# A layer of a hybrid decoder on 8 cores: the output's four stores of 32 partitions against two stores of 64

## The chip, the cores and the metric

The kernel runs on the 8 cores of one Trainium2 chip, as one program with other data for each core. Each core computes 32 of the 256 tokens. The metric is the device time of the slowest core in microseconds (us). Nothing is exchanged between the cores.

## The reference, cut to what matters

One layer, 256 tokens of width 1024, all in float32:

```python
h = x
h = h + concat(rmsnorm(o_a), rmsnorm(o_b)) @ w_out      # two head groups of attention
h = h + memory_cross_attention(rmsnorm(h), rmsnorm(mem), ...)
h = h + peer_ffn(rmsnorm(h), w_q_peer, sub_keys, u, v)   # 8 heads x 16 experts of 16384 for each token
return h                                                 # (1, 256, 1024)
```

In the last sub-layer each token picks 128 experts; for each one the rows of `u` and `v` are fetched, the dot product with `u` goes through a GELU and a gate, and weighs the row of `v`. The sum over the experts, added to `h`, is the output.

## The kernel before, in words

A core owns 32 tokens (`OWN`), and `REP` = `QUADS` = 128 / 32 = 4. The 128 partitions hold pairs of a token and a quarter: partition 32 q + t belongs to token t. The program has three parts in time: the mixing of the two head groups and the memory attention (weights stream in through SP's queue, 31 loads of 1 MB at L370); the choice of the experts (`choose`, L1403); and the stage of the experts.

In the stage of the experts GpSimd fetches, column by column (32 columns, `COLS`), one row of `u` and `v` for each of the 128 partitions with an indirect DMA (L447, and L454 for the last four columns, where `u` and `v` come apart). Four transfers at most are in flight (`IN_FLIGHT`). VectorE takes the dot products (L1445) and spreads the weights (L1453, L1455), ScalarE the GELU (L1062), and TensorE sums the `v` rows into bank 5 of PSUM (L797): four matmuls a column, one for each quarter of the 1024 output columns. Quarter q of the output row of token t so ends on partition 32 q + t, 256 floats wide (`FQ`).

The end is this. VectorE waits for the last matmul (`v_used`, L1478), adds `h_quarters` to the bank and writes `out_rows`, 128 x 256 floats, on all 128 partitions at once (L1479); its semaphore is `out_ready`. `out_rows` is a part of the tile `mem_rows`, and the trace calls it by that name. SP and ScalarE's queue both wait for `out_ready`. SP then issues the stores of the quarters 0 and 2 (L389), ScalarE's queue those of the quarters 1 and 3 (L1073). Each store takes 32 partitions of 1 KB and writes them to a block of 32 rows by 256 columns in DRAM, whose rows lie 4 KB apart, so that each partition is a contiguous run of 1 KB. All four increment the semaphore `stored` by 16, and both engines wait for 64 (L390, L1074). After that the block of the engines ends with a common exchange of semaphores; its instructions have the line L131.

No other instruction of the program stands behind the stores, and all else that SP or ScalarE had to do is done by then. The loads of x (L372), of the small columns (L374), of `mem` (L380) and of the flags (L381) are issued by SP at the start. The load of `mem` is the one transfer of the program whose DRAM side is written with a dimension more: `mem.rearrange("(t p) n -> p t n", p=P)`, with the 128 rows of p outermost.

Of the kernel before, what the change touches and what calls it, by code (L numbers as in the profile page):

```python
# [29 lines left out]
OWN = SEQ // CORES  # L30
REP = P // OWN

QUADS = P // OWN
# [96 lines left out]
def hybrid_layer(nc, x, mem, weights, keys, cols, flags, uv_rows, out):  # L130
    with ExitStack() as ctx:  # L131
# [3 lines left out]
        def sem(name):  # L135
            return ctx.enter_context(nc.semaphore(name))
# [34 lines left out]
        FQ = D // QUADS  # L171
        h_quarters, out_rows = mem_rows[:, 1, 0:FQ], mem_rows[:, 1, FQ:2 * FQ]
# [92 lines left out]
        def bank(b, n=1):  # L265
# [49 lines left out]
        v_half_done = [sem(f"v_half_done{i}") for i in range(HALVED)]  # L315
        dots_done, gelu_done, spread_ready, v_used = (
            sem("dots_done"), sem("gelu_done"), sem("spread_ready"), sem("v_used"))
        out_ready, stored, quartered = sem("out_ready"), sem("stored"), sem("quartered")
        dve_step, act_step, pool_step = sem("dve_step"), sem("act_step"), sem("pool_step")

# [43 lines left out]
        @block.sync  # L364
        def _(sp):
            def load_weights(first, last):
                for n in range(first, last):
                    if n >= WSLOTS:
                        sp.wait_ge(w_used, n - WSLOTS + 1)
                    sp.dma_start(ring[n % WSLOTS], weights[n]).then_inc(w_loaded[n % WSLOTS], 16)  # L370

            sp.dma_start(x_rows[:, 0, :], x[0:P]).then_inc(loaded_x[0], 16)  # L372
            sp.dma_start(x_rows[:, 1, :], x[P:SEQ]).then_inc(loaded_x[1], 16)
            sp.dma_start(gain[:], cols).then_inc(loaded_small, 16)  # L374

            first_parts = weights[0].rearrange("(a r) (b n) -> a (r b) n", a=2, b=2)
            sp.dma_start(ring[0][:, 0:FIRST], first_parts[0]).then_inc(first_loaded, 16)
            sp.dma_start(ring[0][:, FIRST:], first_parts[1]).then_inc(w_loaded[0], 16)
            load_weights(1, PLACE[Q_A, 0])
            sp.dma_start(mem_rows[:], mem.rearrange("(t p) n -> p t n", p=P)).then_inc(loaded_mem, 16)  # L380
            sp.dma_start(flag_bytes[:], flags).then_inc(loaded_const, 16)  # L381
            load_weights(PLACE[Q_A, 0], PLACE[Q_MEM, 0])

            sp.wait_ge(a_scores, 1)
            sp.dma_start(key_room, keys).then_inc(keys_loaded, 16)
            load_weights(PLACE[Q_MEM, 0], NW)
            sp.wait_ge(out_ready, 1)
            for q in range(0, QUADS, 2):
                sp.dma_start(out[:, q * FQ:(q + 1) * FQ], out_rows[q * OWN:(q + 1) * OWN, :]).then_inc(stored, 16)  # L389
            sp.wait_ge(stored, 16 * QUADS)  # L390

        @block.gpsimd
        def _(pool):
# [408 lines left out]
        def _(act):  # L802
# [266 lines left out]
            for m in range(BETWEEN, len(SPANS)):  # L1069
                gelu(m)  # L1070
            act.wait_ge(out_ready, 1)
            for q in range(1, QUADS, 2):
                act.dma_start(out[:, q * FQ:(q + 1) * FQ], out_rows[q * OWN:(q + 1) * OWN, :]).then_inc(stored, 16)  # L1073
            act.wait_ge(stored, 16 * QUADS)  # L1074

        @block.vector
        def _(dve):
# [466 lines left out]
```

## Time and profile before

| what | us |
|---|---|
| three timed executions | 225.26, 227.95, 236.02 |
| their median | 227.95 |
| the profiled execution, its own time | 224.9 |
| its span, first to last instruction, on the slowest core (core 7) | 223.1 |
| spans of the eight cores in it | 219.4 to 223.1 |
| time outside of the span (224.9 - 223.1) | 1.8 |

Durations in the text come from the profiled execution, core 7 where no other is named, so sums are made against 224.9. The three timed executions lie 5% apart, from 225.26 to 236.02. A packet is one piece that a DMA engine moves; the share of a queue is the time of its packets over 16 engines times the stretch.

### The profile page before, as it was taken

The page shows a single profiled execution, that of the slowest core. Times are in us where ns is not written, and L with a number is a line of the kernel's source. Part 1 is how long each engine was busy: PE and PEld are TensorE (multiplying, and loading weights), DVE is VectorE, ACT ScalarE, POOL GpSimd, SP SyncE. Part 2 cuts the span into 40 slices and gives each one's busy share as a digit, 9 for nine tenths or more (in the row PEclk, how much of TensorE's full clock was granted, in tenths as well). Part 3 has the DMA queues.
Part 4 walks back from the last instruction along what each step waited for, and adds up shares of the span by engine and source line. Part 5 has one row for each costly group of instructions (what it writes and reads, how often), then busy time and mean ns, then how long its engine had stood idle before and what let it go on. Part 6 is the DMA issues. An engine that isn't in the chain of part 4 may idle for free.

```text
span 223.1 us, 3908 instructions; the slowest of 8 cores (219.4 to 223.1 us)
## 1 busy us (share of the span) xinstructions
PE 138.7 (62%) x1528; PEld 101.0 (45%) x1528; DVE 125.3 (56%) x424; ACT 69.4 (31%) x168; POOL 51.1 (23%) x58
## 2 busy tenths in 40 slices
PE   5899999999999997998737106006405032140643
PEld 4799989888867875985523002002102010010210
DVE  0298884588772626322397269998535442445630
ACT  2781498748834532113261611030000000000000
POOL 4000025000000000000073243234434344467300
PEclk9999999999999999999996755555755855555665
DMA  6999999999999999999999999999999999999961
GB/s 157 281 330 320 349 327 335 350 333 325 344 341 329 335 332 333 341 341 328 325 306 308 314 344 344 347 341 338 341 338 344 345 322 360 331 350 301 298 251 32
DMA packets 11139, 70.87 MB, mean 318 GB/s; under 512 B 1264, under 2 KB 1648, under 8 KB 3440
## 3 DMA queue, kind: packets, MB, share of 16 engines
q1 hardware_dynamic: 5840, 37.00, 49.9%
q0 software_dynamic: 5184, 33.56, 44.4%
q8 instruction: 12, 0.20, 0.5%
q14 instruction: 7, 0.06, 0.1%
q10 hardware_dynamic: 96, 0.07, 0.1%
HBM read 70.48 MB, written 0.13 MB: 317 GB/s over the span
## 4 chain that ended last, share of the span: by engine, by line
DMA 37%; PE 34%; DVE 16%; ACT 5%; issue 4%; POOL 2%; POOLq 1%; SPq 0%; DVEq 0%; ACTq 0%
DMA room<-uv_rows,expert_i 28%; PE ps L471 8%; DMA room<-uv_rows,halved_i 5%; PE ps L532 5%; PE ps L592 3%; DMA x_rows<-x 3%; PE ps L483 3%; DVE room L1445 3%; PE ps L562 2%; DVE junk L1392 2%; PE ps L544 2%; PE ps L585 2%; ACT w_hi L864 2%; PE ps L720 2%; POOL room L454 1%
## 5 line engine op out<-in xcount | busy, mean ns | idle before, releaser
L797 PE MATMUL ps<-room,k_memt 128*32 128x256 f32 x256 | 28.3, 604 | 67.7 <-DVE k_memt L1455 62.5
L1445 DVE SCALAR_TENSOR_TENSOR room<-room,mem_rows 128x1024 f32<-128x1024 f32 x32 | 38.8, 1224 | 36.0 <-DMA room<-uv_rows,expert_i 33.3
L797 PEld LDWEIGHTS ps<-room,k_memt 128*32 128x32 f32 x256 | 10.2, 157 | 85.2 <-DVE k_memt L1455 68.8
L447 POOL DMA_INDIRECT room<-uv_rows,expert_i x28 | 34.2, 1223 | 48.5 <-DMA room<-uv_rows,expert_i 39.3
L1062 ACT ACTIVATE acts<-dots,root_of 128x4 f32<-128x4 f32 (+1 forms) x9 | 2.7, 298 | 72.3 <-DVE room L1445 72.3
L345 POOL TENSOR_TENSOR stage<-stage 128x4 f32<-128x4 f32 x1 | 0.2, 199 | 74.5 <-DVE stage L1375 74.5
L562 PE MATMUL ps<-room,turned 128*32 128x256 f32 x192 | 13.0, 421 | 5.2 <-DMA room<-weights 5.0
L1116 DVE TENSOR_TENSOR ring_lo<-room,w_hi 128x2048 fp32r<-128x2048 f32 x6 | 13.7, 2288 | 3.8 <-ACT w_hi L864 3.8
L483 PE MATMUL ps<-stage,x_rows 128*128 128x256 f32 x64 | 14.2, 381 | 0.0
L592 PE MATMUL ps<-ident 128*128 128x128 f32 x74 | 12.1, 324 | 1.7 <-POOL ident L402 1.7
L483 PEld LDWEIGHTS ps<-stage,x_rows 128*128 128x128 f32 x64 | 12.1, 190 | 2.0 <-issue 0.4
L592 PEld LDWEIGHTS ps<-ident 128*128 128x128 f32 x74 | 11.4, 238 | 2.1 <-POOL ident L402 1.7
L562 PEld LDWEIGHTS ps<-room,turned 128*32 128x32 f32 x192 | 6.8, 118 | 9.8 <-issue 6.4
L454 POOL DMA_INDIRECT room<-uv_rows,halved_i x8 | 9.9, 1237 | 4.4 <-PE ps L797 2.0
L864 ACT ACTIVATE w_hi<-room 128x2048 fp32r<-128x2048 f32 x5 | 9.6, 1915 | 2.6 <-DMA room<-weights 2.6
L1122 DVE SCALAR_TENSOR_TENSOR x_lo<-ps,gain,x_hi 128x128 fp32r<-128x128 f32 x16 | 4.4, 343 | 9.9 <-ACT x_hi L869 9.9
L419 POOL TENSOR_SCALAR const<-flag_bytes 128x512 f32<-128x512 uint8 x1 | 1.7, 1749 | 28.3 <-DMA flag_bytes<-flags 28.3
L843 ACT ACTIVATE room<-ps,gain 128x256 f32<-128x256 f32 x16 | 6.6, 470 | 3.3 <-PE ps L483 3.3
L1392 DVE SCALAR_TENSOR_TENSOR junk<-const,stage 128x54 f32<-128x54 f32 (+1 forms) x31 | 6.2, 253 | 0.1
L544 PE MATMUL ps<-room,turned 128*32 128x128 f32 x192 | 5.9, 274 | 0.6 <-DVE turned L1311 0.6
L544 PEld LDWEIGHTS ps<-room,turned 128*32 128x32 f32 x192 | 5.1, 110 | 1.3 <-DVE turned L1311 0.8
L1122 DVE SCALAR_TENSOR_TENSOR m_lo<-ps,gain,m_hi 128x128 fp32r<-128x128 f32 x16 | 4.3, 344 | 2.2 <-ACT m_hi L869 2.2
(221 smaller groups left out, 255.8 us busy)
## 6 DMA issues: line engine op xcount, KB each, us to landing
room<-weights SPq DMA_DIRECT2D x31, 1024.0 KB, 15.2
x_rows<-x SPq DMA_DIRECT2D x2, 512.0 KB, 6.1
room<-weights SPq DMA_DIRECT2D x2, 512.0 KB, 8.8
mem_rows<-mem SPq DMA_DIRECT2D x1, 1024.0 KB, 23.9
stage<-keys SPq DMA_DIRECT2D x1, 1024.0 KB, 10.0
room<-uv_rows,expert_i POOLq DMA_INDIRECT x28, 11.4
flag_bytes<-flags SPq DMA_DIRECT2D x1, 128.0 KB, 24.3
room<-uv_rows,halved_i POOLq DMA_INDIRECT x8, 11.8
```

Of the source, the lines that this page charges most:

```text
L447: pool.indirect_dma_start(out=place, out_offset=None, in_=uv_rows, in_offset=bass.IndirectOffsetOnAxis(ap=expert_i[:, j // TOPK, j % TOPK: ...
L454: pool.indirect_dma_start(out=place[:, w * D:(w + 1) * D], out_offset=None, in_=halves, in_offset=bass.IndirectOffsetOnAxis(ap=halved_i[:, ...
L471: ins = pe.matmul(bank(b + t), x_[:, 4 * a + k, t * P:(t + 1) * P], w[:, k, :], start=(a == 0 and k == 0 and m == 0), stop=(a == 1 and k = ...
L483: ins = pe.matmul(ps[:, b, k % 2 * SEQ:][:, 0:SEQ], x_rows[:, s, k * P:(k + 1) * P], weighed[s], start=(s == 0), stop=(s == 1))
L532: ins = pe.matmul(ps[:, b + c // 2, (c % 2) * SEQ:][:, 0:SEQ], w[:, k, c * P:(c + 1) * P], x_[:, 4 * a + k, :], start=(a == 0 and c % 2 == ...
L544: ins = pe.matmul(ps[c * OWN:(c + 1) * OWN, b, 0:P], turned[:, 4 * a + k, :], raw_of(n)[:, k, c * P:(c + 1) * P], start=(first and k == 0) ...
L562: ins = pe.matmul(ps[c * OWN:(c + 1) * OWN, b, 0:2 * P].rearrange("p (u n) -> p u n", u=2), turned[:, 4 * a + k, :], both[:, :, k, c * P:( ...
L592: pe.matmul(ps[:, b, 0:P], ident[:], ident[:], start=True, stop=True)
L797: ins = pe.matmul(ps[q * OWN:(q + 1) * OWN, 5, 0:FQ], spread[:, j, :], gathered[j % GSLOTS][:, D + q * FQ:][:, 0:FQ], start=(j == 0), stop ...
L864: act.activation(hi_of(n), raw_of(n), ACT.Copy).then_inc(w_hi_ready, 1)
L1116: dve.tensor_tensor(lo_of(n), raw_of(n), hi_of(n).bitcast(F32), ALU.subtract).then_inc(w_lo_ready, 1)
L1445: dve.scalar_tensor_tensor(row, row, 1.0, x_rep, ALU.mult, ALU.mult, accum_out=dots[:, j:j + 1]).then_inc(dots_done, 1)
```

## The change

The output tensor gets a second view, `out_quarters`, with the quarter as the first of three dimensions: shape 4 x 32 x 256, steps 256, 1024 and 1 elements. SP stores the quarters 0 and 1 from partitions 0 to 63 with one DMA, ScalarE's queue the quarters 2 and 3 from partitions 64 to 127 with one DMA. The source is written as 64 partitions by 256, the destination as 2 x 32 x 256. The bytes and their places are the same. Two DMAs increment `stored` by 16 each, and both engines wait for 32.

```diff
@@ -315,6 +315,7 @@
+        out_quarters = out.rearrange("t (q n) -> q t n", q=QUADS)
         out_ready, stored, quartered = sem("out_ready"), sem("stored"), sem("quartered")
@@ -385,9 +386,8 @@
             sp.wait_ge(out_ready, 1)
-            for q in range(0, QUADS, 2):
-                sp.dma_start(out[:, q * FQ:(q + 1) * FQ], out_rows[q * OWN:(q + 1) * OWN, :]).then_inc(stored, 16)
-            sp.wait_ge(stored, 16 * QUADS)
+            sp.dma_start(out_quarters[0:2], out_rows[0:2 * OWN, :]).then_inc(stored, 16)
+            sp.wait_ge(stored, 32)
@@ -1069,9 +1069,8 @@
             act.wait_ge(out_ready, 1)
-            for q in range(1, QUADS, 2):
-                act.dma_start(out[:, q * FQ:(q + 1) * FQ], out_rows[q * OWN:(q + 1) * OWN, :]).then_inc(stored, 16)
-            act.wait_ge(stored, 16 * QUADS)
+            act.dma_start(out_quarters[2:4], out_rows[2 * OWN:4 * OWN, :]).then_inc(stored, 16)
+            act.wait_ge(stored, 32)
```

## Rows read from the trace of the kernel before

**Rows 1.** The page: head, slices of DMA and GB/s, the chain by engine.

```profile
span 223.1 us, 3908 instructions; the slowest of 8 cores (219.4 to 223.1 us)
...
DMA  6999999999999999999999999999999999999961
GB/s 157 281 330 320 349 327 335 350 333 325 344 341 329 335 332 333 341 341 328 325 306 308 314 344 344 347 341 338 341 338 344 345 322 360 331 350 301 298 251 32
...
DMA 37%; PE 34%; DVE 16%; ACT 5%; issue 4%; POOL 2%; POOLq 1%; SPq 0%; DVEq 0%; ACTq 0%
```

**Rows 2.** The chain that ended last, its end: start us, us, what.

```profile
206.71 11.80 DMA room<-uv_rows,halved_i
...
218.64 1.11 PE ps L797 x8
...
219.85 0.42 DVE mem_rows L1479
```

**Rows 3.** The timeline's end: start us, us, engine line op.

```profile
219.85 0.42 DVE L1479 TENSOR_TENSOR mem_rows<-mem_rows,ps 128x256 f32<-128x256 f32 x1 [4.32 <-PE ps L797]
220.30 0.83 SPq L389 DMA_DIRECT2D out<-mem_rows  x2
220.30 1.21 ACTq L1073 DMA_DIRECT2D out<-mem_rows  x2
```

**Rows 4.** Instructions on the output tensor: issue ns min/median/max, starts, landings.

```profile
L389 SPq DMA_DIRECT2D out<-mem_rows x2: 362/389/416, 220.3 to 220.7; - x2
L1073 ACTq DMA_DIRECT2D out<-mem_rows x2: 394/588/783, 220.3 to 220.7; - x2
...
DMA to landing us min/median/max: 1.5/1.7/2.0
```

**Rows 5.** Instructions of line L131, the end of the block.

```profile
L131 SPq COMPARE_BRANCH  x1: 33/33/33, 222.7 to 222.7; - x1
...
L131 SPq EVENT_SEMAPHORE  x1: 17/17/17, 223.0 to 223.0; - x1
```

**Rows 6.** DMA from 220.3 to 223.1 us: slices, packets, queues.

```profile
DMA  0000000040005567441654104542000000020000
...
DMA packets 194, 0.15 MB, mean 53 GB/s; under 512 B 64, under 2 KB 192, under 8 KB 192
...
q1 hardware_dynamic: 96, 0.07, 8.9%
q10 hardware_dynamic: 96, 0.07, 8.8%
```

**Rows 7.** Windows: stretch, us, busy of PE, PEld, DVE, ACT, POOL, PEclk, DMA share, GB/s.

```profile
220.30:221.00 0.70, 0.00 (x0) 0.00 (x0) 0.00 (x0) 0.00 (x0) 0.00 (x0) 0.50 0.04 12
221.00:222.30 1.30, 0.00 (x0) 0.00 (x0) 0.00 (x0) 0.00 (x0) 0.00 (x0) 0.50 0.38 101
222.30:223.10 0.80, 0.00 (x0) 0.00 (x0) 0.00 (x0) 0.00 (x0) 0.00 (x0) 0.50 0.02 10
```

**Rows 8.** DMA queues over the whole span: packets, MB, share of 16 engines.

```profile
q1 hardware_dynamic: 5840, 37.00, 49.9%
q10 hardware_dynamic: 96, 0.07, 0.1%
```

**Rows 9.** Issues of SP by line: ns min/median/max, first and last start.

```profile
L370 SPq DMA_DIRECT2D room<-weights x31: 327/328/2608, 3.3 to 102.2; - x31
L380 SPq DMA_DIRECT2D mem_rows<-mem x1: 757/757/757, 7.2 to 7.2; - x1
L381 SPq DMA_DIRECT2D flag_bytes<-flags x1: 798/798/798, 8.0 to 8.0; - x1
```

**Rows 10.** Two other cores, 2 and 3: issues, landings and the end.

```profile
219.01 0.83 SPq L389 DMA_DIRECT2D out<-mem_rows  x2
219.01 0.87 ACTq L1073 DMA_DIRECT2D out<-mem_rows  x2
...
L131 SPq EVENT_SEMAPHORE  x1: 17/17/17, 222.2 to 222.2; - x1
...
217.24 1.19 ACTq L1073 DMA_DIRECT2D out<-mem_rows  x2
...
L131 SPq EVENT_SEMAPHORE  x1: 17/17/17, 220.0 to 220.0; - x1
```

## The prediction, written before the run

> **What bounds the kernel now.** I read the page first, from the top. Its head says that the slowest core spans 223.1 us, and its slices that the DMA engines are nine tenths busy or more in 37 of 40 slices, at some 300 to 350 GB/s [rows 1]. The chain by engine agrees in kind: DMA holds 37% of it, TensorE 34%, VectorE 16%, and the DMA queues of SP and ScalarE 0% [rows 1]. The kernel as a whole is therefore a stream of transfers, and the output is no part of that: it is 0.13 MB of 70.9 MB, and it can't start before everything else is done.
>
> So I read the end by itself. The chain's last pieces are a fetch of the last columns (11.80 us, to 218.5), eight matmuls (1.11 us) and the final addition on VectorE (0.42 us, from 219.85, so to 220.27) [rows 2]. At 220.30 both queues start to issue [rows 3]. From there nothing computes, and the tail has four parts:
> - Issue and way to the first packet: 220.30 to about 221.0. The window 220.30 to 221.00 has a DMA share of 0.04, and the next one 0.38 [rows 7]. In the slices of 0.07 us the one busy mark before that is the instruction packet; the stores begin at the twelfth slice, 220.3 + 11 x 0.07 = 221.07 [rows 6].
> - Movement: 221.0 to 222.3, 1.3 us [rows 7], with the last busy slice before the gap at 220.3 + 28 x 0.07 = 222.26 [rows 6].
> - Last packet to the last count of the semaphore and SP's next instruction: to 222.7 [rows 5].
> - The closing exchange: 222.7 to 223.0, and the end at 223.1 [rows 5].
>
> The tail is 223.1 - 220.3 = 2.8 us, and all of it is on the path that sets the end. Cores 2 and 3 have 222.2 - 219.0 = 3.2 and 220.0 - 217.2 = 2.8 us [rows 10]. The whole change lies in this tail, 1.2% of the time, and no cover is there: what it costs or gives back shows in full. A measurement of this kernel can tell about 2% from no change, which is 4.6 us, more than the whole tail.
>
> **The change part by part.** Removed: one issue on each queue. The issues take 362 and 416 ns on SP, 394 and 783 ns on ScalarE's queue [rows 4]. The second issue starts 0.4 us after the first [rows 4], so the packets of the second store start some 0.4 us later than they could; on ScalarE the longer issue can make it up to 0.8 us. If the movement were otherwise the same, one issue would give back about 0.4 us, and not more than 0.8.
>
> The waits change from 64 to 32 counts. Nobody is queued behind them but the block's end, and both sets of counts come with the last packet. I cost them at nothing: there is no work that could be held up by them, so there is no cover to lose either.
>
> The view `out_quarters` is computed when the program is built and has no instruction.
>
> Changed: how the pieces are laid over the engines. This is the term that decides. First what stays: 128 partitions of 1 KB go out as 128 pieces of 1 KB, since a quarter of a row is contiguous and the next one is 4 KB further. The tail has 192 small packets under 2 KB, of which 64 are under 512 B, so 128 data packets and 64 semaphore packets [rows 6]. 64 over four stores is 16 for each store: each of today's stores is split over 16 engines, with 32 / 16 = 2 partitions on each. Now the split: today both sides of a store are a pattern of 32 rows by 256, and the 32 rows are shared out. In the changed kernel the DRAM side is 2 x 32 x 256, and its outermost dimension is the quarter, of size 2. If the shares are cut along the outermost dimension, there are two of them, with 32 pieces of 1 KB each, on two engines, and 14 stand idle. The rows of `mem` don't speak against it: there too a dimension was added, but the 128 rows of p stayed outermost (front, L380). No row of this trace has a transfer with a small outermost dimension, so this step is an inference from the code.
>
> The Trainium skill, page "DMA: Bandwidth & Descriptors", section "Why a DMA increments its semaphore by 16 and not by 1", states the cut: the number of engines is the largest one up to 16 that divides the size of the slowest dimension that isn't 1 on both sides. By it today's stores have 16, with which the 16 semaphore packets of each [rows 6] agree, and the changed ones 2. The section "Rules for kernel authors" of the same page has two rules that pull apart here: to coalesce small transfers into one, which would give back the 0.4 us, and never to lead with a dimension under 16. The same section on the semaphore has it that a queue of this kind takes the lowest-numbered engines; no row here shows which engines a queue takes.
>
> Price of a piece. The two queues' packets took 8.9% and 8.8% of 16 engines in 2.8 us [rows 6], together 0.177 x 16 x 2.8 = 7.9 us. Over all 192 packets that is 41 ns each, which is the lower end for a data packet; over the 128 data packets alone 62 ns, the upper end, since the small ones take something. Another row for a busy engine: SP's queue over the whole span moved 37.00 MB with 49.9% of 16 x 223.1 us [rows 8], 1781 us, so 48 ns for each KB in large packets under load. I take 55 ns, midway between 48 and 62: the 48 is from packets of 6.3 KB on average (37.00 MB over 5840), so it has next to nothing of what a packet may cost by itself, and the 62 has all of the small packets' time in it.
>
> Both queues issue at 220.30 and both have two shares. If both take the same two engines, each engine has 2 x 32 = 64 pieces to move, one after another: 64 x 55 ns = 3.5 us, in place of the 1.3 us in which the pieces go out today. Ends: 64 x 41 = 2.6 us and 64 x 62 = 4.0 us. The start stays at 221.0: one issue precedes the first packet before and after. I cost the issue itself the same as the first one today, about 0.4 us; the nearest rows are 327 ns for a load of 128 partitions and 757 and 798 ns for the two slowest of the early ones, which stand in a full queue [rows 9]. So its end is 0.4 us more or 0.1 us less. The stretch after the last packet, 0.8 us [rows 7], I leave as it is: it is for one last count and the closing exchange, and fewer counts (4 in place of 64) can't make the last one earlier than its data.
>
> Sum against the profiled execution: 224.9 + (3.5 - 1.3) = 224.9 + 2.2 = 227.1 us. The term that went (the second issue) is inside of the 1.3 us and must not be taken off again. With the ends: 224.9 + (2.6 - 1.3) - 0.1 = 226.1, and 224.9 + (4.0 - 1.3) + 0.4 = 228.0.
>
> The profiled execution stands 3.05 us under the median shown. The executions at hand are 224.9, 225.26, 227.95 and 236.02; the mean of the lower three is 226.0. I put the forecast at 226.0 + 2.2 = 228.2 us, rounded up to 228.3 for the far one.
>
> **The rivals.**
>
> A. All 16 engines carry the stores (it ends on the other side: not slower). The mechanism: before the instruction is made, both patterns are brought to a common form whose outermost dimension is the 32 rows, or the engines are shared out by partitions of the source, which has 64. For it: the source side has 64 partitions and all earlier stores were split by 16 [rows 6]. Against it: the two sides have to be walked in the same order, quarter by quarter, and a reordering would take a step over partitions inside. Price: the second issue goes, 0.4 us back, at most 0.8. Time 226.0 - 0.4 = 225.6 us. It decides if each changed store shows 16 small packets instead of 2.
>
> B. Two engines for each queue, but different ones. Each engine moves 32 pieces, 32 x 55 = 1.8 us in place of 1.3: + 0.5 us, 226.5. For it: nothing in the trace; against it: today both queues use all 16, so neither has engines of its own [rows 6].
>
> C. Slower by over 2%: each store falls onto one engine, or two engines without any overlap of a piece with the next. One engine has 128 x 55 = 7.0 us, 7.0 - 1.3 = + 5.7 us, 231.7. On two engines it would take 64 pieces of 93 ns or more to reach + 4.6 us (1.3 + 4.6 = 5.9 us, over 64), half above my upper end. For it: a piece is written to DRAM, and only 62 ns with many engines at work bounds it; against: 128 pieces on 16 engines in 1.3 us.
>
> D. The change is not seen at all, since which core ends last and how long the fetches before take moves more than the tail does: the cores' spans are 219.4 to 223.1 us in one execution [rows 1]. That alters no mechanism; it widens the range.
>
> **How the numbers follow.** The forecast (two engines, the same for both queues) 0.78; A 0.12; B 0.04; C 0.06. Faster by over 2% has no mechanism in a tail of 2.8 us, of which 0.8 at most can go; I leave 0.02 for executions that scatter. Slower by over 2% takes C and the same 0.02: 0.08. The rest, 0.90, is within 2%. The range: low end from rival A, 225.6, less 0.6 for the scatter of the lower executions, 225.0. High end: 227.95 with the upper end of the sum, + 3.1, is 231.05; I go to 232.5 to reach C's 231.7 and a part of the scatter toward 236.02.
>
> **What would show each step right or wrong.** In the changed kernel's tail: two issues and not four, each some 0.4 us; small packets 4 and not 64, so 66 packets on q10 in place of 96 (80 would be rival A); the DMA share between the first and the last piece near 2/16 = 0.13 and not 0.38; that stretch about 3.5 us long (2.6 to 4.0); landings 4 to 5 us after the issue in place of 1.5 to 2.0; and the tail from the end of the addition to the end of the span near 5.0 us and not 2.8. A stretch of some 1.8 us at the share of 4/16 would be rival B, one at 1/16 rival C. Everything ahead of 220 us should be unchanged but for scatter. The prediction is wrong if the tail is under 4 us or over 6.5.

## The result, and the profile after

The changed kernel's median is 229.28 us over 21 executions, that of the kernel before 227.95 us over as many. Ten of the 21 executions of each kernel were in a slower state, at 236.0 to 240.8 us, and the comparison leaves them out. The ratio of the others is 1.0111, with a 95% interval of 1.0078 to 1.0144. Each of the two medians is the highest of the eleven executions that are left, so they lie only 1.3 us apart; the means of the eleven, 225.8 and 228.3 us, lie 2.5 us apart. So the change costs 1.1%, some 2.5 us, and it is within the 2% called no change in the forecast's chances. Its profiled execution took 228.13 us, with a span of 226.2 us on core 5.

The page of the changed kernel, its head and the rows of two DMA queues, which answer to [rows 1, 8]:

```profile
span 226.2 us, 3906 instructions; the slowest of 8 cores (222.1 to 226.2 us)
...
q1 hardware_dynamic: 5810, 37.00, 49.2%
...
q10 hardware_dynamic: 66, 0.07, 0.1%
```

Two instructions fewer, and 30 packets fewer on each of the queues q1 and q10, with the same bytes (5840 and 96 before): 66 packets are 64 pieces of 1 KB and 2 counts of a semaphore. Each store is cut in two. A share of a store is, from here on, the part of it that one DMA engine moves; the small packets count the shares. (The DMA share in the views is another thing, the busy part of all 16 engines.)

The instructions on the output tensor (ns min/median/max, first and last start) and the last one of the block's end, core 5, which answer to [rows 4, 5]:

```profile
L389 SPq DMA_DIRECT2D out<-mem_rows x1: 665/665/665, 220.4 to 220.4; - x1
L1072 ACTq DMA_DIRECT2D out<-mem_rows x1: 1122/1122/1122, 220.4 to 220.4; - x1
...
L131 SPq EVENT_SEMAPHORE  x1: 17/17/17, 226.2 to 226.2; - x1
```

DMA from 220.4 to 226.2 us in slices of 0.145 us, then packets and queues, against [rows 6]:

```profile
DMA  0000200001101111120011111111111100000000
...
DMA packets 133, 0.14 MB, mean 24 GB/s; under 512 B 4, under 2 KB 132, under 8 KB 132
...
q1 hardware_dynamic: 66, 0.07, 4.5%
q10 hardware_dynamic: 66, 0.07, 3.2%
```

And the window of the plateau (stretch, us, busy of PE, PEld, DVE, ACT, POOL, clock, DMA share, GB/s), against [rows 7]:

```profile
221.50:225.10 3.60, 0.00 (x0) 0.00 (x0) 0.00 (x0) 0.00 (x0) 0.00 (x0) 0.50 0.12 36
```

The slices show a low, long plateau (the single mark ahead of it, in slice 4, is an instruction packet; slices are counted from 0). Before, the pieces went out in 1.3 us at a share of 0.38. Now they need 3.6 us at 0.12, and two engines of 16 that never rest would be 0.125. The queues' packets took (4.5% + 3.2%) x 16 x 5.8 us = 7.1 us, so 56 ns for each of 128 pieces, and 3.6 us on each of two engines. That is a mean. The times of packets overlap in places: slice 17 has 2 tenths, more than two engines have to give, and the two slices after it have under half a tenth.

Three stretches of the plateau tell more (221.6 to 222.8, 223.5 to 224.3, 224.5 to 225.1 us, core 5):

```profile
DMA packets 34, 0.03 MB, mean 29 GB/s; under 512 B 0, under 2 KB 34, under 8 KB 34
...
DMA packets 39, 0.04 MB, mean 49 GB/s; under 512 B 1, under 2 KB 39, under 8 KB 39
q1 hardware_dynamic: 20, 0.02, 6.9%
q10 hardware_dynamic: 19, 0.02, 6.8%
...
DMA packets 28, 0.03 MB, mean 46 GB/s; under 512 B 1, under 2 KB 28, under 8 KB 28
```

In the first stretch all packets are q1's, in the second both queues move pieces, in the third all packets are q10's. Two queues together go no faster (49 GB/s) than one alone (46 GB/s), which is what two engines in common look like; with two engines each, the second stretch would have twice the rate of the third. (The cores 0, 2, 4 and 6 don't show this: there q10's first piece comes only 3.3 us after its issue, when q1 is nearly done. Their movement is 3.5 us as well.) At 49 GB/s each of the two engines moves a piece in 42 ns. At the plateau's start it took 70 ns (34 pieces on two engines in 1.2 us). The 56 ns lie between these two paces.

The tail, from the first issue to the end of the span, is 226.2 - 220.4 = 5.8 us and was 2.8. Where the 3.0 us came from, to within the rounding: the first piece moves in slice 9, 9 x 0.145 = 1.3 us after the issue, where it was 0.8 (+ 0.5); movement 3.5 and not 1.2 (+ 2.3); from the last piece to the end 1.1 and not 0.8 (+ 0.3).

The last 0.3 are a matter of the core. DMA of core 2 of the kernel before, from 219.0 to 222.2 us, in slices of 0.08 us:

```profile
DMA  0000000000446873177852040000000000000000
```

Its pieces start in slice 10, at 219.8, and end at about 220.8 (the mark in slice 23 is an instruction packet); the span ends at 222.2, so 1.4 us pass after the last piece. Over the eight cores of before this stretch takes 0.8 us on the cores 3 and 7 and 1.1 to 1.4 us on the six others, and the movement takes 1.2 us on those two and 0.9 to 1.1 on the six. In the changed kernel it is 1.1 us on every core. The whole tail is 2.8 to 3.2 us on the eight cores of before and 5.8 to 5.9 on those of the changed kernel: some 2.9 us more, of which 2.5 are movement and 0.4 the later start, and nothing is left for the end. All before 220 us is as it was: the final addition starts at 219.94 us, before at 219.85.

### The profile page after: what moved, and what is told of

Same layout as the page of the kernel before. It is cut to its first block, busy times and chain, and to the rows that moved or that the text cites. A ratio compares the mean times of both kernels' runs of the same rounds, so it can differ in the third digit from the quotient of the medians.

```text
span 226.2 us, 3906 instructions; the slowest of 8 cores (222.1 to 226.2 us)
## 1 busy us (share of the span) xinstructions
PE 140.4 (62%) x1528; PEld 102.1 (45%) x1528; DVE 125.3 (55%) x424; ACT 69.3 (31%) x168; POOL 50.2 (22%) x58
## 4 chain that ended last, share of the span: by engine, by line
DMA 49%; PE 25%; DVE 6%; issue 6%; ACT 5%; POOL 3%; SPq 2%; POOLq 1%; DVEq 0%; ACTq 0%
DMA room<-uv_rows,expert_i 36%; DMA room<-weights 9%; PE ps L471 8%; DMA room<-uv_rows,halved_i 5%; PE ps L483 3%; PE ps L562 2%; ACT w_hi L864 2%; PE ps L592 2%; POOL room L454 2%; PE ps L720 2%; SPq L371 1%; PE ps L569 1%; PE ps L496 1%; POOLq L131 1%; PE ps L544 1%
## 5 line engine op out<-in xcount | busy, mean ns | idle before, releaser
L797 PE MATMUL ps<-room,k_memt 128*32 128x256 f32 x256 | 29.1, 622 | 65.5 <-DVE k_memt L1454 61.2
L447 POOL DMA_INDIRECT room<-uv_rows,expert_i x28 | 33.1, 1181 | 49.9 <-DMA room<-uv_rows,expert_i 38.6
L562 PE MATMUL ps<-room,turned 128*32 128x256 f32 x192 | 13.6, 433 | 4.9 <-DMA room<-weights 4.7
L592 PE MATMUL ps<-ident 128*128 128x128 f32 x74 | 11.6, 314 | 1.7 <-POOL ident L402 1.7
L592 PEld LDWEIGHTS ps<-ident 128*128 128x128 f32 x74 | 10.9, 229 | 2.1 <-POOL ident L402 1.7
L562 PEld LDWEIGHTS ps<-room,turned 128*32 128x32 f32 x192 | 7.5, 121 | 9.4 <-issue 5.4
L544 PEld LDWEIGHTS ps<-room,turned 128*32 128x32 f32 x192 | 5.1, 110 | 1.3 <-DVE turned L1310 0.8
## 6 DMA issues: line engine op xcount, KB each, us to landing
room<-uv_rows,halved_i POOLq DMA_INDIRECT x8, 11.7
```

Source lines behind the costliest of these rows:

```text
L447: pool.indirect_dma_start(out=place, out_offset=None, in_=uv_rows, in_offset=bass.IndirectOffsetOnAxis(ap=expert_i[:, j // TOPK, j % TOPK: ...
L544: ins = pe.matmul(ps[c * OWN:(c + 1) * OWN, b, 0:P], turned[:, 4 * a + k, :], raw_of(n)[:, k, c * P:(c + 1) * P], start=(first and k == 0) ...
L562: ins = pe.matmul(ps[c * OWN:(c + 1) * OWN, b, 0:2 * P].rearrange("p (u n) -> p u n", u=2), turned[:, 4 * a + k, :], both[:, :, k, c * P:( ...
L592: pe.matmul(ps[:, b, 0:P], ident[:], ident[:], start=True, stop=True)
L797: ins = pe.matmul(ps[q * OWN:(q + 1) * OWN, 5, 0:FQ], spread[:, j, :], gathered[j % GSLOTS][:, D + q * FQ:][:, 0:FQ], start=(j == 0), stop ...
```

## The experiments

All are read by the same ruler: the tail on the slowest core, the packets of the two queues, and the pieces on the busiest engine. The movement is the stretch between the first and the last busy slice of the stores. Only the first experiment was timed often enough for a ratio; of the others, executed one to three times, only the tails and packets are used.

**The same number of stores without the dimension more.**

```diff
-    out = nc.dram_tensor("out", (OWN, D), F32, kind="ExternalOutput").ap()
+    out = nc.dram_tensor("out", (P, D // QUADS), F32, kind="ExternalOutput").ap()
-            sp.dma_start(out_quarters[0:2], out_rows[0:2 * OWN, :]).then_inc(stored, 16)
+            sp.dma_start(out[0:2 * OWN, :], out_rows[0:2 * OWN, :]).then_inc(stored, 16)
-            act.dma_start(out_quarters[2:4], out_rows[2 * OWN:4 * OWN, :]).then_inc(stored, 16)
+            act.dma_start(out[2 * OWN:4 * OWN, :], out_rows[2 * OWN:4 * OWN, :]).then_inc(stored, 16)
```

> The output tensor in DRAM is 128 x 256 (each quarter a block of 32 rows; the host puts the quarters side by side), so a store of 64 partitions has one outer dimension of 64 on both sides and no dimension more. One store on each queue, as in the changed kernel. Theory (the pieces are shared out along the outermost dimension): 16 engines again, 16 small packets on each queue, so 80 packets a queue and not 66; all 128 pieces out in 0.7 to 1.2 us; the tail from the first issue to the end of the span 2.4 to 2.8 us (before 2.8, changed 5.8); time 0.996 to 1.001 of the kernel before. Rival (a store of 64 partitions costs that much more whatever its pattern, in the issue or in the movement): issue near 0.67 us as in the changed kernel, tail over 4 us, time 1.005 or more.

Measured: ratio to the kernel before 1.0021, interval 0.999 to 1.0053. Issues on core 3, the slowest; then DMA from 220.2 to 223.1 us, in slices of 0.0725 us:

```profile
L388 SPq DMA_DIRECT2D out<-mem_rows x1: 532/532/532, 220.2 to 220.2; - x1
```

```profile
DMA  0000000200000004879898520000000000000000
...
q1 hardware_dynamic: 80, 0.07, 10.1%
q10 hardware_dynamic: 80, 0.07, 6.7%
```

80 packets a queue are 64 pieces and 16 counts: 16 shares are back, and with them a high, short plateau. The tail is 223.1 - 220.2 = 2.9 us. So it isn't the 64 partitions of a store that cost the 2.5 us; the rival is out. But the issue that was saved isn't given back either. The movement is down to 0.7 us from 0.9 to 1.2, while the first piece comes 1.1 us after the issue (15 slices) and not 0.8. The end takes 1.1 us, no more than on six cores of the kernel before. Over the eight cores the tail is 2.9 to 3.1 us, against 2.8 to 3.2. The issue of 64 partitions takes 532 ns.

**Half of the change.** SP's store as in the changed kernel, the other queue with two stores of 32.

```diff
-            act.dma_start(out_quarters[2:4], out_rows[2 * OWN:4 * OWN, :]).then_inc(stored, 16)
+            for q in range(2, QUADS):
+                act.dma_start(out[:, q * FQ:(q + 1) * FQ], out_rows[q * OWN:(q + 1) * OWN, :]).then_inc(stored, 16)
```

> Only SP's half of the change: SP stores quarters 0 and 1 with one 2 x 32 x 256 store, the other queue keeps two stores of 32 partitions. Theory (two lowest engines carry all of SP's 64 pieces, the other queue's 64 are spread over 16, 4 on each): SP's queue 66 packets, the other 96; the busiest engines have 36 pieces, 36 x 57 ns = 2.05 us; first packet 1.15 us after the issue and about 1 us after the last, so a tail near 4.2 us, 3.8 to 4.5. Rival (SP's store is slow by itself, whatever the other queue has: 2.75 us from its first to its last packet as in the changed kernel): tail 4.8 to 5.0 us.

The issue on core 5:

```profile
222.13 0.67 SPq L389 DMA_DIRECT2D out<-mem_rows  x1
```

Its queues from 222.1 to 226.4 us:

```profile
q10 hardware_dynamic: 96, 0.07, 5.6%
q1 hardware_dynamic: 66, 0.07, 5.6%
```

The issue starts at 222.13, so the tail is 226.4 - 222.1 = 4.3 us, inside of the theory's 3.8 to 4.5 and under the rival's 4.8. The cost scales with the pieces on the two engines that SP's store uses (36 in place of 64). It was a single execution, but its eight cores agree, with tails of 4.1 to 4.4 us.

**One store of four shares.**

```diff
-            sp.dma_start(out_quarters[0:2], out_rows[0:2 * OWN, :]).then_inc(stored, 16)
+            sp.dma_start(out_quarters, out_rows).then_inc(stored, 16)
```

(and no store on the other queue)

> One store of all 128 partitions on SP, destination 4 x 32 x 256, nothing on the other queue. Theory (outermost dimension 4, so four engines with 32 pieces each): 132 packets on SP's queue, 4 of them small; 32 x 57 ns = 1.8 us of movement at a DMA share near 4/16 = 0.25; tail 3.8 to 4.3 us, 1.5 us or more under the changed kernel's 5.8. Rival (the dimension more or the number of pieces of one issue sets the cost): the issue doubles to 1.3 us and the tail is 5.5 us or more.

Issue on core 3, then DMA from 221.4 to 225.5 us:

```profile
L389 SPq DMA_DIRECT2D out<-mem_rows x1: 682/682/682, 221.4 to 221.4; - x1
```

```profile
DMA  0000000010001212222313222231100000000000
...
DMA packets 133, 0.14 MB, mean 34 GB/s; under 512 B 4, under 2 KB 132, under 8 KB 132
```

Four small packets, so four shares for an outermost dimension of 4. The plateau is twice as high and half as long as that of the changed kernel: 17 slices of 0.1025 us, 1.7 us, against 32 x 57 = 1.8 us. The tail is 225.5 - 221.4 = 4.1 us. One store with twice the pieces is 1.7 us shorter than two stores at once, and its issue is no longer than that of the half as large one (682 ns, 665 ns). So it isn't the number of pieces in one issue that makes the issue or the tail long.

**Both stores from one queue.**

```diff
-            act.dma_start(out_quarters[2:4], out_rows[2 * OWN:4 * OWN, :]).then_inc(stored, 16)
+            sp.dma_start(out_quarters[2:4], out_rows[2 * OWN:4 * OWN, :]).then_inc(stored, 16)
```

> The changed kernel's two stores, both issued by SP one after the other, nothing on the other queue. Theory (all stores of two shares land on the same two engines, whichever queue issues them): 132 packets on SP's queue, 4 small; movement 3.5 us, tail 5.5 to 6.2 us. Rival (the second queue starts its packets 1.2 to 2.0 us late, and this lateness makes a part of the loss): without it the tail falls to 5.2 us or less.

```profile
L389 SPq DMA_DIRECT2D out<-mem_rows x1: 673/673/673, 219.4 to 219.4; - x1
L390 SPq DMA_DIRECT2D out<-mem_rows x1: 519/519/519, 220.1 to 220.1; - x1
```

DMA of the same core 6, from 219.4 to 225.2 us:

```profile
DMA  0000100001100111110111111111111000000000
```

The tail is 225.2 - 219.4 = 5.8 us, as with two queues, and the plateau is the same. The second queue's long issue in the changed kernel (1122 ns) costs nothing by itself, and a second queue gains nothing here. This alone doesn't show that the engines are the same; the rates of the changed kernel's stretches do.

**Few shares without a dimension more.** The stores of the first experiment, cut at partition 62 and not at 64.

```diff
-            sp.dma_start(out[0:2 * OWN, :], out_rows[0:2 * OWN, :]).then_inc(stored, 16)
+            sp.dma_start(out[0:62, :], out_rows[0:62, :]).then_inc(stored, 16)
-            act.dma_start(out[2 * OWN:4 * OWN, :], out_rows[2 * OWN:4 * OWN, :]).then_inc(stored, 16)
+            act.dma_start(out[62:P, :], out_rows[62:P, :]).then_inc(stored, 16)
```

> As e1_flat_two (output tensor of 128 x 256 in DRAM, no dimension more), but SP stores 62 partitions and the other queue 66. Theory (the number of shares is the largest one up to 16 that divides the size of the outermost dimension, whether or not there is a dimension more): SP's store has 2 shares of 31 pieces, so 64 packets on its queue, 2 of them small; the other has 11 shares of 6, so 77 packets, 11 small. The busiest engine has 31 + 6 = 37 pieces, 37 x 57 ns = 2.1 us of movement; tail 3.9 to 4.6 us. Rival (it is the dimension more that confines a store to few engines): 16 small packets or about as many on both queues, and the tail of e1_flat_two, 2.9 us.

The issue on core 7, then DMA from 223.7 to 227.7 us:

```profile
L388 SPq DMA_DIRECT2D out<-mem_rows x1: 332/332/332, 223.7 to 223.7; - x1
```

```profile
DMA  0000002014564311101111111111100000000000
...
q10 hardware_dynamic: 77, 0.07, 5.9%
q1 hardware_dynamic: 64, 0.06, 5.8%
```

Both counts are as expected to the packet: 62 + 2 and 66 + 11. The slices show the two stores one over the other, eleven engines first, and then two engines at 1 for the rest. The tail is 227.7 - 223.7 = 4.0 us, 1.1 us over that of the cut at 64. The queues' packets took 11.7% x 16 x 4.0 = 7.5 us, 58 ns a piece. From slice 8 to slice 28 it is 21 x 0.1 = 2.1 us. That is 37 pieces of 58 ns (2.1 us), while 31 would take 1.8 us, so it agrees with eleven engines of the one store that include both of the other. It doesn't prove it, since the pace within one tail varies (42 to 70 ns in the changed kernel).

**One store, all partitions, no dimension more.**

```diff
-            sp.dma_start(out[0:2 * OWN, :], out_rows[0:2 * OWN, :]).then_inc(stored, 16)
+            sp.dma_start(out, out_rows).then_inc(stored, 16)
```

(and no store on the other queue)

> As e1_flat_two, but one store of all 128 partitions on SP, no dimension more. Theory (a wider store pays for the issue it saves with a later first packet, which grows with the partitions of the issue): 144 packets, 16 small, on SP's queue; issue 0.53 to 0.9 us; first packet 1.1 us or more after the start of the issue, 8 pieces an engine, some 0.5 to 1.0 us of movement; tail 2.7 to 3.2 us. Rival (the first packet's delay is fixed and only the number of issues counts): issue under 0.4 us and a tail of 2.5 us or less.

Core 3, the issue, then DMA from 223.6 to 226.7 us:

```profile
L388 SPq DMA_DIRECT2D out<-mem_rows x1: 347/347/347, 223.6 to 223.6; - x1
```

```profile
DMA  0000000000078999320110000000000000000000
...
q1 hardware_dynamic: 144, 0.13, 13.2%
```

Here the theory missed in its first half: the issue takes 347 ns, and the first piece moves some 0.8 us after it (in slice 10 or 11 of 0.0775 us), as early as with 32 partitions. A delay that grows with the partitions of a store isn't what held the first experiment back. The rival missed as well: the tail is 226.7 - 223.6 = 3.1 us and not 2.5 or less. The last pieces straggle, and 1.2 us pass from the last one to the end. Over the eight cores the tail is 2.8 to 3.1 us, again no other than before.

**Pieces of half the size.** Only the first half of each quarter is stored, the other half of the output is left out.

```diff
-            sp.dma_start(out_quarters[0:2], out_rows[0:2 * OWN, :]).then_inc(stored, 16)
+            sp.dma_start(out_quarters[0:2, :, 0:FQ // 2], out_rows[0:2 * OWN, 0:FQ // 2]).then_inc(stored, 16)
```

(and the same on the other queue)

> The changed kernel, but only the first 128 of the 256 columns of each quarter are stored: the same 64 pieces on two engines, each of 512 B instead of 1 KB; the other half of the output is not written. If a piece costs by its bytes (48 ns for a KB as in the large loads, 9 ns fixed): 33 ns a piece, 2.1 us of movement, tail 4.3 to 4.8 us. If a piece costs the same whatever its size: 55 ns, 3.5 us of movement, tail 5.7 to 5.9 us. In between by what share of the 55 ns is fixed.

Core 7, queues from 225.0 to 229.0 us:

```profile
q1 hardware_dynamic: 66, 0.03, 3.0%
q10 hardware_dynamic: 66, 0.03, 2.9%
```

The packets took 5.9% x 16 x 4.0 = 3.8 us, 29 ns each, and the tail is 229.0 - 225.0 = 4.0 us. 56 ns for 1 KB and 29 ns for 512 B leave 2 to 3 ns that don't go by bytes. A piece costs by its bytes, some 54 ns for a KB on one engine in the mean of this tail; the expectation (33 ns, 4.3 us or more) had the fixed part too large.

**Many shares with a dimension more.** The four stores of before, each 32 x 2 x 128 on both sides.

```diff
+        out_halves = out.rearrange("t (h q n) -> q t h n", h=2, q=QUADS)
+        row_halves = out_rows.rearrange("p (h n) -> p h n", h=2)
-                sp.dma_start(out[:, q * FQ:(q + 1) * FQ], out_rows[q * OWN:(q + 1) * OWN, :]).then_inc(stored, 16)
+                sp.dma_start(out_halves[q], row_halves[q * OWN:(q + 1) * OWN]).then_inc(stored, 16)
```

(and the same on the other queue)

> The four stores of 32 partitions of the kernel before, with a dimension more that stands inside: each store is 32 x 2 x 128 on both sides (the two halves of a quarter go 512 columns apart in DRAM, and the host puts the columns back in order). Theory (only the size of the outermost dimension counts, here 32): 16 shares for each store; each queue has 2 x (64 pieces of 512 B + 16 small) = 160 packets, 32 small; movement of 256 pieces of 29 ns on 16 engines, 1.0 to 1.6 us; tail 2.8 to 3.6 us. Rival (a dimension more confines a store to few engines): under 16 small packets a queue and a tail over 4 us. Besides: if the dimension more is what makes the changed kernel's issue 0.67 us long, these issues take 0.6 us or more each instead of 0.36.

Core 1, issues, then DMA from 223.9 to 226.9 us:

```profile
L391 SPq DMA_DIRECT2D out<-mem_rows x2: 582/632/683, 223.7 to 224.4; - x2
L1075 ACTq DMA_DIRECT2D out<-mem_rows x2: 687/712/737, 223.7 to 224.4; - x2
```

```profile
DMA  0000200000000026696310047885209000000000
...
q1 hardware_dynamic: 160, 0.07, 9.3%
```

160 packets, 32 of them small: a dimension more leaves all 16 shares if it isn't the outermost. The tail is 226.9 - 223.7 = 3.2 us. What the dimension does cost is the issue: 582 to 737 ns each, where two-dimensional ones of the same 32 partitions take 362 to 416 ns on SP. The first piece moves at 223.9 + 14 x 0.075 = 224.95, 1.3 us after the first issue (223.69), as in the changed kernel. So the third dimension alone, in a store of 32 partitions, is enough for the 0.5 us at the start of the changed kernel's tail. That the 64 partitions have no part in it isn't shown: the flat pair of 64 starts 0.3 us late without such a dimension. And the length of an issue hangs on its place too: the second store of the changed kernel's form took 519 ns where the first took 673 (both stores from one queue).

**An outermost dimension that is prime.**

```diff
-                act.dma_start(out[:, q * FQ:(q + 1) * FQ], out_rows[q * OWN:(q + 1) * OWN, :]).then_inc(stored, 16)
+            act.dma_start(out[0:OWN - 1, 3 * FQ:], out_rows[3 * OWN:4 * OWN - 1, :]).then_inc(stored, 16)
+            act.dma_start(out[:, FQ:2 * FQ], out_rows[OWN:2 * OWN, :]).then_inc(stored, 16)
+            act.dma_start(out[OWN - 1:OWN, 3 * FQ:], out_rows[4 * OWN - 1:4 * OWN, :]).then_inc(stored, 16)
```

> The kernel before, with the last quarter's store cut into one of 31 rows, which goes first on its queue, and one of 1 row, which goes last; no dimension more. Theory (shares divide the size of the outermost dimension, and 31 is prime): the 31 rows go on one engine, so that queue has 31 + 1, 32 + 16 and 1 + 1 packets, 82 in all, 18 of them small; the busiest engine has 31 + 3 x 2 + 1 = 38 pieces, 38 x 57 ns = 2.2 us of movement; tail 3.8 to 4.5 us. Rival (the engines are always shared as evenly as they can be): about 96 or more packets and a tail of 2.8 to 3.3 us.

The first issues on core 3:

```profile
223.92 0.82 SPq L389 DMA_DIRECT2D out<-mem_rows  x2
```

Its packets from 223.7 to 227.8 us:

```profile
DMA packets 180, 0.15 MB, mean 36 GB/s; under 512 B 50, under 2 KB 178, under 8 KB 178
...
q1 hardware_dynamic: 96, 0.07, 6.8%
q10 hardware_dynamic: 82, 0.07, 5.3%
```

82 packets on that queue, and 50 small ones in all, 32 of them of the two untouched stores: 18, as expected. The tail is 227.8 - 223.92 = 3.9 us. One row less in one store of four, stored by itself instead, costs more than 1 us of tail.

The runs side by side; "pieces" are those on the busiest engine by the rule of shares, with 1 KB each but where it is said:

| kernel | shares of its stores | pieces | tail, us |
|---|---|---|---|
| before | 16, 16, 16, 16 | 8 | 2.8 |
| changed | 2, 2 | 64 | 5.8 |
| flat, two | 16, 16 | 8 | 2.9 |
| half changed | 2, 16, 16 | 36 | 4.3 |
| one of four shares | 4 | 32 | 4.1 |
| both on SP | 2, 2 | 64 | 5.8 |
| flat, 62 and 66 | 2, 11 | 37 | 4.0 |
| flat, one | 16 | 8 | 3.1 |
| half pieces | 2, 2 | 64 of 512 B | 4.0 |
| dimension inside | 16 x 4 | 16 of 512 B | 3.2 |
| 31 rows | 16, 16, 1, 16, 1 | 38 | 3.9 |

The kernel before varies from 2.8 to 3.2 us over its cores, so the flat pair and the flat single store can't be told from it by their tails, and the flat pair not by its time either. None beats it.

## Why the prediction was right, and where its steps missed

The forecast was 2.2 us more and the measurement is some 2.5 us (1.0111 of 226 us), with 229.28 us inside of the range of 225.0 to 232.5. That the forecast of 228.3 us meets the mean of the eleven executions to the tenth is luck: its base of 226.0 was 0.2 too high and its rise 0.3 too small.

- **The cut along the outermost dimension** was an inference from the code, and it is shown. The small packets count the shares: 2, 4, 1, 2 and 11, and 16, for outermost dimensions of 2, 4, 31, 62 and 66, and 32 or 64. It doesn't matter whether a dimension more is there. The stores of 31 and 62 rows settle that it is the size of the outermost dimension. The rule of the Trainium skill, page "DMA: Bandwidth & Descriptors", section "Why a DMA increments its semaphore by 16 and not by 1", that the number is the largest one up to 16 that divides both sides' slowest dimension, agrees with each of these counts.
- **The same two engines for both queues.** Both queues together move 49 GB/s and one alone 46 GB/s, and the movement is 3.5 us and not 1.8. So rival B is out. That these are the lowest-numbered ones, as the same section has it, no row here shows, since packets are not listed by engine.
- **55 ns a piece, 64 pieces, 3.5 us.** Measured 56 ns and 3.5 us. The term that decided was right in kind and in size. The size was in part luck: it is the mean of two paces, 70 ns at the plateau's start and 42 ns in its second half, and the text took one price for all pieces, midway between bounds of 48 and 62.
- **1.3 us of movement before.** By the slices of [rows 6] the stores begin at the thirteenth slice (221.14 us) and not at the twelfth, and the movement is 1.1 to 1.2 us. This term was some 0.1 us too large, and on six cores of the eight it would have been 0.9 to 1.1.
- **The start stays where it is, and so does the end.** The first half of this step missed. The issue takes 665 ns on SP and not 362, and the first piece moves 0.4 to 0.5 us later; the text had 0.4 us as the end of its bounds and took nothing. A third dimension alone gives both. The end is 1.1 us on all cores, 0.3 us over core 7 of before and no more than its six usual cores have; the 0.8 us that the text kept was that of an unusual core. The tail was forecast near 5.0 us and is 5.8. In the whole time that difference isn't seen: 2.2 us would be a ratio of 1.0097 and 3.0 us one of 1.0133, and both are in the interval.
- **One issue saved gives back 0.4 us** was said of rival A. The flat pair is rival A made real, and it has a tail of 2.9 us and a ratio of 1.0021. The give-back is not there: what the movement gains, the start loses. Rival A's 225.6 us was a mis-sized term.
- **Rival C** is out for this kernel: two shares and not one, and 56 ns and not 93. Its mechanism does exist, as the store of 31 rows on one engine shows.

What stays open: why the issue of 64 flat partitions takes 532 ns on SP, that of 62 takes 332 and that of all 128 takes 347; why ScalarE's queue takes 1122 ns for the changed kernel's store, where the third dimension alone gives 687 to 737; why the first pieces of the plateau take 70 ns and the later ones 42; and why the way from the last piece to the end is 0.8 us on two cores of before and 1.1 us or more on the others. It was not tried to tell these apart.

## What to carry to other kernels

Count the small packets of a transfer: they are its shares, and the pieces on the busiest engine, times some 56 ns for each KB in the mean, are what its movement took at the end of this kernel where it has few shares. Before stores are merged by putting a dimension in front, look at the size of that dimension; the Trainium skill has this as a rule in "DMA: Bandwidth & Descriptors", section "Rules for kernel authors" (put a multiple of 16 outermost), and here the breach cost 2.3 us of movement against at most 0.4 us of issue. A change that lies wholly in an uncovered tail can be forecast from the tail alone, however busy the rest of the kernel is.

## What was not expected of the hardware

A third dimension in the pattern costs 0.2 to 0.3 us an issue on SP (632 ns at the median against 389) and delays the first piece by 0.4 to 0.5 us, even with all 16 shares. On the same two engines a piece of 1 KB takes 70 ns at the start of the plateau and 42 ns later. Two stores started 0.4 us apart on each of two queues were as fast to the end as one on each.
